# A new order of the pairs in the WKV input stage, and of the merge units behind the first tiles of the WKV stage

**Profile.** The page is one execution under the profiler, slowest core; times in us unless marked ns, Lnnn a source line. Parts: engine busy times, 40 slices in busy tenths (PEclk is TensorE's granted clock), DMA queues, the critical chain, the costliest instruction groups (busy, mean ns, idle before and its releaser), DMA issues. The chain is left out here.

```text
span 1084.9 us, 17432 instructions; the slowest of 8 cores (1063.0 to 1084.9 us)
## 1 busy us (share of the span) xinstructions
PE 831.9 (77%) x7173; PEld 589.7 (54%) x7173; DVE 617.7 (57%) x924; ACT 370.1 (34%) x560; POOL 259.3 (24%) x321
## 2 busy tenths in 40 slices
PE   5859999888688579989850848598588775758996
PEld 2437777763344347766640423464448775327884
DVE  0547888622488864878860388543006343218986
ACT  1054333112342126877760000121221211137774
POOL 0161111001356422353441039300008310000000
PEclk9879999959788889999975869799799896888998
DMA  9522222173854142554427958547441322978980
GB/s 270 195 97 79 80 95 78 39 242 101 232 211 156 63 161 73 175 168 138 131 67 258 278 174 292 178 127 254 165 118 50 90 85 80 339 294 268 330 352 19
DMA packets 86815, 179.17 MB, mean 165 GB/s; under 512 B 35664, under 2 KB 57488, under 8 KB 77776
## 3 DMA queue, kind: packets, MB, share of 16 engines
q1 hardware_dynamic: 85008, 152.89, 44.3%
q10 hardware_dynamic: 1728, 25.17, 6.2%
HBM read 159.92 MB, written 18.12 MB: 164 GB/s over the span
## 5 line engine op out<-in xcount | busy, mean ns | idle before, releaser
L293 PE MATMUL ada_ps<-ada_w,ada_wide 128*128 128x512 f32 x128 | 63.5, 656 | 25.4 <-DMA ada_w<-in_w_ada 25.4
L213 DVE TENSOR_TENSOR ff_w_lo<-fu_raw,ff_w_hi 128x2048 fp32r<-128x2048 f32 x33 | 75.4, 2292 | 11.0 <-ACT ff_w_hi L209 11.0
L136 PE MATMUL cv_ps<-h_hi,cv_w_hi 128*128 128x512 f32 x160 | 65.5, 409 | 13.1 <-POOL h_lo L428 11.8
L209 ACT ACTIVATE ff_w_hi<-fu_raw 128x2048 fp32r<-128x2048 f32 x33 | 63.2, 1917 | 17.1 <-PE ff_pu L2229 11.9
L586 DVE SCALAR_TENSOR_TENSOR cv_acc<-cv_pad,vec,cv_acc 128x512 f32<-128x512 f32 (+1 forms) x96 | 65.7, 684 | 4.0 <-POOL cv_pad L492 1.1
L136 PE MATMUL cv_ps<-h_lo,cv_w_hi 128*128 128x512 f32 x160 | 63.4, 396 | 0.0
L136 PE MATMUL cv_ps<-h_hi,cv_w_lo 128*128 128x512 f32 x160 | 63.2, 395 | 0.0
L136 PE MATMUL rw_pa<-h_hi,rw_w_hi 128*128 128x512 f32 x128 | 53.9, 421 | 8.3 <-DVE rw_w_lo L1387 8.3
L293 PEld LDWEIGHTS ada_ps<-ada_w,ada_wide 128*128 128x128 f32 x128 | 26.7, 213 | 58.7 <-issue 54.6
L1747 PE MATMUL wk_ps<-wk_ab 64*64 64x64 f32 x640 | 16.8, 275 | 51.0 <-DMA wk_ab<-scratch_chan 35.2
L136 PE MATMUL rw_pa<-h_hi,rw_w_lo 128*128 128x512 f32 x128 | 52.3, 408 | 0.0
(11 more groups left out here) (372 smaller groups left out, 2090.5 us busy)
## 6 DMA issues: line engine op xcount, KB each, us to landing
fu_raw<-in_w_gu SPq DMA_DIRECT2D x22, 1024.0 KB, 11.3
ada_w<-in_w_ada SPq DMA_DIRECT2D x8, 2048.0 KB, 14.1
wk_ring<-in_w_m ACTq DMA_DIRECT2D x8, 2048.0 KB, 10.9
rw_w<-in_w_rkv SPq DMA_DIRECT2D x8, 1664.0 KB, 8.0
cv_w_raw<-in_w_xbc SPq DMA_DIRECT2D x24, 512.0 KB, 3.5
fu_raw<-in_w_down SPq DMA_DIRECT2D x11, 1024.0 KB, 10.3
dt_z_w<-in_w_z SPq DMA_DIRECT2D x4, 2048.0 KB, 14.6
wk_ring<-in_w_ada ACTq DMA_DIRECT2D x4, 2048.0 KB, 12.8
```

Source lines behind the costliest of these rows:

```text
L136: last = pe.matmul(out, a[:, k, :], b[:, k, :], start=(k == 0 and n == 0), stop=(k == KD - 1 and n == len(terms) - 1))
L209: act.activation(hi[:, u % self.SLOTS_HI, :], self.raw[:, u % self.SLOTS_RAW, :], ACT.Copy).then_inc(self.high, 1)
L213: dve.tensor_tensor(lo[:, u % self.SLOTS_HI, :], self.raw[:, u % self.SLOTS_RAW, :], hi[:, u % self.SLOTS_HI, :].bitcast(F32), ALU.subtrac ...
L293: last = pe.matmul(self.ps[:, n % self.banks, :], self.wide[:, k, :], wt[:, k, :], start=(k == 0), stop=(k == KD - 1))
```

**Starting point.**

| what | us |
|---|---|
| kernel before, median of 3 | 1090.39 |
| the profiled execution's own time / its span (core 4, the slowest) | 1086.73 / 1084.9 |
| spans of the eight cores | 1063.0 to 1084.9 |
| PE / DVE / ACT / POOL busy, whole span | 831.9 / 617.7 / 370.1 / 259.3 |
| input stage, first projection to last store issued | 406.9 to 572.0 |
| PE busy in 425:557 of it | 119.2 of 132 |
| PE waits in it: on the low part of a weight (L1387) / on the squared k (L1316) | 8.3 / 5.3 |
| DVE, mean of one: low part of a weight L1387 / kk L1430 (two of them) / K_HAT L1435 / A_HAT L1441 / B_HAT L1444 / bonus L1448 | 1.62 / 0.55 / 0.82 / 0.81 / 0.81 / 0.27 |
| DVE, mixing of one v, start to end | 1.76 to 2.0 |
| WKV stage, first load issued / first Z product on PE | 575.9 / 697.7 |
| WKV stage, DMA share in 572:585, 585:597, 597:612 | 0.65, 0.98, 0.97 |

**Computes.**

```python
r, wlf, wlb, k, v, alf, alb, glo = jnp.split(xx, ...)          # xx = h @ w_in, mixed with its shifted neighbour
w_logit = w0 + tanh([wlf, wlb]) @ w2
decay = exp(-exp(-softplus(-w_logit) - 0.5))
a = sigmoid(a0 + [alf, alb] @ a2)
kk = to_heads(k * k_k);  kk = kk * rsqrt(sum(kk * kk, -1) + 1e-12)
k_dir = k[None] * (1 + (a - 1) * k_a)
# the recurrence, for both directions
sa = einsum(s, -kk)
s = s * decay + sa * (kk * a) + v * k
y = einsum(s, r)
bonus = sum(rh * k_mean * r_k, -1) * vh
# the merge behind it
mix = (g_m * (y_m @ w_m_out) + g_r * (y_r @ w_r_out)) @ w_o    # g_m, g_r = sigmoid(h @ w_gates)
```

**Change tried.** Three things are rearranged; nothing that is computed changes. In the input stage each step now handles the outputs of pair n, the v projection, norm and decays of pair n+1, and the r and k projections, logits and gates of pair n+2. The entries of the four-bank ring follow this order. The stores of v get semaphores of their own, and POOL, ACT and DVE wait for single readers where they waited for groups of them. In the WKV stage the first four tiles stand ahead of the first gate unit GR, and the two first weight units are asked for when the second and the fourth tile have landed.

The core of the diff (the stores, `norm` and `sum_bonus` and some waits are cut):

```diff
     SEQUENCE = [(0, x) for x in LOGITS]
-    for n in range(PAIRS):
-        SEQUENCE += [(n, "norm"), (n, "bonus")]
-        SEQUENCE += [(n + 1, x) for x in LOGITS] if n + 1 < PAIRS else []
+    for n in range(-1, PAIRS):
+        SEQUENCE += [(n, "bonus")] if n >= 0 else []
+        SEQUENCE += [(n + 1, "norm")] if n + 1 < PAIRS else []
+        SEQUENCE += [(n + 2, x) for x in LOGITS] if n + 2 < PAIRS else []
...
         @block.tensor
...
+            proj(0, 0)
+            logits(0)
+            proj(0, 1)
+            for n in range(-1, PAIRS):
+                if n >= 0:
+                    sum_bonus(n)
+                if n + 1 < PAIRS:
                     proj(n + 1, 2)
+                    norm(n + 1)
+                if n + 2 < PAIRS:
+                    proj(n + 2, 0)
+                    logits(n + 2)
+                    proj(n + 2, 1)
...
         @block.scalar
...
+            for n in range(-1, PAIRS - 1):
+                if n + 2 < PAIRS:
+                    round_up(n + 2, 1)
+                act.wait_ge(a_done, 3 * (n + 1) + 2)
+                if n >= 0:
+                    act.wait_ge(kk_done, 2 * n + 2)
+                act.activation(inv[:, :], k_[:, (n + 1) % 2, :], ACT.Square, scale=g.v("k_k")[:, n + 1:n + 2]).then_inc(sq_done, 1)
+                take(n + 1, 2)
+                inverse(n + 1)
+                decays(n + 1)
+                if n + 2 < PAIRS:
+                    take(n + 2, 0)
+                    round_up(n + 2, 2)
+                    take(n + 2, 1)
+                    gates(n + 2)
...
         @block.vector
...
+            for n in range(-1, PAIRS):
+                if n >= 0:
+                    ends = gg[:, n % 2, :].rearrange("p (c t) -> p c t", t=WC)
+                    dve.wait_ge(g_done, n + 1)
+                    dve.tensor_tensor(carry[:, n, :], ends[:, :, 0], ends[:, :, WC - 1], ALU.min).then_inc(carried, 1)
                 if n + 1 < PAIRS:
+                    scans(n + 1)
+                if n + 2 < PAIRS:
+                    low_part(n + 2, 1)
+                if n >= 0:
+                    inputs(n)
                 if n + 1 < PAIRS:
+                    mix(n + 1, 2)
+                if n >= 0:
+                    outputs(n)
+                if n + 2 < PAIRS:
+                    low_part(n + 2, 2)
+                if n + 1 < PAIRS:
+                    weigh(n + 1)
+                if n + 2 < PAIRS:
+                    mix(n + 2, 0)
+                    mix(n + 2, 1)
...
-    SEQ = pair_of(0) + [("GR", 0)] + pair_of(1) + pair_of(2) + [("GR", 1)] + pair_of(3) + pair_of(4) + [("GM", 0), ("GM", 1), ("PO", 0)]
+    SEQ = [(x, c) for x in ("NT", "KT") for c in FIRST[0:4]] + [("GR", 0)] + pair_of(2) + pair_of(3) + [("GR", 1)] + pair_of(4)
+    SEQ += [("GM", 0), ("GM", 1), ("PO", 0)]
...
-            load_unit(0)
-            load_unit(1)
+            for t in (0, 1):
+                act.wait_ge(chan_in[2 * t + 1], 16)
+                load_unit(t)
```

More of the change, by code:

```diff
@@ L1149, in phase_rwkv_in @@
     bonus_done, carried = sem("rw_bonus_done"), sem("rw_carried")
-    chan_out = [sem("rw_chan_out0"), sem("rw_chan_out1")]
-    CHAN_STORES = 5
+    chan_out, val_out = ([sem(f"rw_{n}_out{s}") for s in (0, 1)] for n in ("chan", "val"))
+    CHAN_STORES = 4
     PARTS = 3
@@ L1186, in load, with store_val @@
                 pair_w.load(sp, n)
+            def store_val(n):
+                half, j = n // (PAIRS // 2), n % (PAIRS // 2)
+                sp.wait_ge(a_done, 3 * n + 3)
+                sp.dma_start(stored.val[:, half, :, j, :].rearrange("u p t -> p u t"), tiles_of(v_[:, n % 2, :]))\
+                  .then_inc(val_out[n % 2], 16)
             def store_chan(n):
@@ L1190, in store_chan @@
                 half, j = n // (PAIRS // 2), n % (PAIRS // 2)
-                sp.wait_ge(a_done, 3 * n + 3)
-                sp.dma_start(stored.val[:, half, :, j, :].rearrange("u p t -> p u t"), tiles_of(v_[:, s, :])).then_inc(chan_out[s], 16)
+                sp.wait_ge(rhat, 2 * n + 2)
+                sp.dma_start(stored.chan_r[:, half, :, j, :].rearrange("d p t -> p d t"), r_hat[:, s, :, :]).then_inc(chan_out[s], 16)
                 for q, made in ((K_HAT, khat), (A_HAT, ahat), (B_HAT, bhat)):
@@ L1196, in store_chan @@
                       .then_inc(chan_out[s], 16)
-                sp.wait_ge(rhat, 2 * n + 2)
-                sp.dma_start(stored.chan_r[:, half, :, j, :].rearrange("d p t -> p d t"), r_hat[:, s, :, :]).then_inc(chan_out[s], 16)
+            load(2)
+            store_val(0)
             for n in range(PAIRS):
-                if n + 2 < PAIRS:
-                    load(n + 2)
+                if n + 3 < PAIRS:
+                    load(n + 3)
                 store_chan(n)
+                if n + 1 < PAIRS:
+                    store_val(n + 1)
             for s in (0, 1):
                 sp.wait_ge(chan_out[s], 16 * CHAN_STORES * PAIRS // 2)
+                sp.wait_ge(val_out[s], 16 * PAIRS // 2)
         @block.tensor
@@ L1237, in logits, with norm @@
                 last.then_inc(b_full, 1)
[L1239 to L1246, removed]
+            def norm(n):
                 free(n, "norm")
@@ L1249, in _, with sum_bonus @@
                 pe.matmul(bank(n, "norm"), g.head_ones, inv[:, :], start=True, stop=True).then_inc(b_full, 1)
-                if ahead:
-                    proj(n + 1, 1)
+            def sum_bonus(n):
                 free(n, "bonus")
@@ L1254, in _ @@
                 pe.matmul(bank(n, "bonus")[:, 0:OWN], g.head_ones, kds[:, :], start=True, stop=True).then_inc(b_full, 1)
-                if ahead:
-                    logits(n + 1)
-                    proj(n + 1, 2)
+            proj(0, 0)
[5 more added lines that the diff above has]
+                if n + 1 < PAIRS:
+                    proj(n + 1, 2)
+                    norm(n + 1)
[3 more added lines that the diff above has]
+                    proj(n + 2, 1)
         @block.scalar
@@ L1262, in take @@
                 s, dst = n % 2, (r_, k_, v_)[x]
[L1263 to L1267, removed]
+                if n >= 2:
+                    if x == 0:
+                        act.wait_ge(rhat, 2 * (n - 1))
+                        act.wait_ge(rk_done, n - 1)
+                    elif x == 1:
+                        act.wait_ge(kk_done, 2 * (n - 1))
+                        act.wait_ge(kd_done, n - 1)
+                    else:
+                        act.wait_ge(bonus_done, n - 1)
+                        act.wait_ge(val_out[s], 16 * (n // 2))
                 i, cols = 3 * n + x, OWN if x == 0 else T
@@ L1286, in gates @@
                     act.wait_ge(ahat, n - 1)
-                    act.wait_ge(khat, n - 1)
                 for m, name, dst, bias in ((0, "w", dec, "w0"), (1, "a", rate, "a0")):
@@ L1300, in gates, with inverse @@
                 last.then_inc(b_act, 1)
[L1302 to L1324, removed]
+            def inverse(n):
                 act.wait_ge(b_full, use(n, "norm") + 1)
@@ L1328, in _, with decays @@
                 act.activation(inv[:, :], inv[:, :], ACT.Exp, scale=-0.5).then_inc(root_done, 1)
[L1329 to L1336, removed]
+            def decays(n):
+                s = n % 2
+                act.wait_ge(before, n + 1)
+                if n >= 2:
+                    act.wait_ge(carried, n - 1)
+                    act.wait_ge(rhat, 2 * (n - 1))
+                act.activation(gg[:, s, :], cum[:, s, :], ACT.Exp, scale=-LOG_DECAY).then_inc(g_done, 1)
+                act.activation(dec[:, s, :], dec[:, s, :], ACT.Exp, scale=-LOG_DECAY).then_inc(gbef_done, 1)
+                act.activation(cum[:, s, :], cum[:, s, :], ACT.Exp, scale=LOG_DECAY).then_inc(ginv_done, 1)
@@ new lines, in _ @@
+            for x in (1, 2):
+                round_up(0, x)
+            for x in (0, 1):
+                take(0, x)
+            gates(0)
+            act.wait_ge(tiny_set, 1)
+            for n in range(-1, PAIRS - 1):
[13 more added lines that the diff above has]
+                    gates(n + 2)
@@ L1338, in _ @@
         @block.gpsimd
         def _(pool):
[L1340 to L1359, removed]
@@ new lines, in _ @@
+            for n in range(-1, PAIRS):
+                m, s = n + 1, (n + 1) % 2
+                if m < PAIRS:
+                    pool.wait_ge(cum_done, m + 1)
+                    pool.tensor_tensor(dec[:, s, :], cum[:, s, :], dec[:, s, :], ALU.subtract).then_inc(before, 1)
+                if n >= 0:
+                    pool.wait_ge(kk_done, 2 * n + 2)
+                    pool.tensor_tensor(rate[:, n % 2, :], rate[:, n % 2, :], kk[:, :], ALU.mult).then_inc(kk_a, 1)
+                if m < PAIRS:
+                    r, k = r_[:, s, :], k_[:, s, :]
+                    pool.wait_ge(rate_done, m + 1)
+                    pool.wait_ge(a_done, 3 * m + 2)
+                    pool.tensor_tensor(kd[:, s, 0:T], kd[:, s, 0:T], k, ALU.mult)
```

(47 more changed lines are left out.)

**Predicted.** The prediction took PE to set the input stage's pace, with the new order closing a loop through the bonus bank. It summed 1090 + 16 (input stage) - 18 (WKV stage) = 1088 us, between 1066 and 1110.

**Effect.** New time over old: 1.0429, so slower.

| | us |
|---|---|
| kernel after, median of 4 | 1139.45 (1130.75 to 1166.96) |
| kernel before, median of 4 | 1088.41 |
| ratio, after to before | 1.0429, 95% interval 1.0349 to 1.0509: slower |
| profiled execution after: own time / its span (core 2, the slowest) | 1130.75 / 1129.0 |
| spans of the eight cores | 1099.2 to 1129.0 |

The account below looks back on a forecast made before the run.

Parts of the forecast that it names:

- PE sets the pace of the stage before: Input stage: PE busy 119.2 us of 132, so at most some 12 us of PE waits can be saved.
- the ring of four banks closes a loop through the bonus: Input stage: own logits of pair n+2 need the bank freed by pair n's bonus, made behind scans of n+1.
- this loop takes 21.5 to 23 us, and costs 16 to 24: Input stage: durations give 23.2 us a pair, 21.5 to 23 with overlap; six rounds add 16 to 24 us.
- the sum: Bonus loop: projection 5.7, gates 5.9, scans 3.7, low part 1.6, inputs 2.7, v 1.9, bonus 1.1, logits 0.6: 23.2 us.
- the clock: Input stage, slow case: new idle time also lowers PE's granted clock, and the kernel ends near 1112 us.
- the tail behind the last projection: End of the input stage: the tail gets shorter by 3 us or so.
- the WKV stage wins 18 us: WKV stage: solving and Z start 15 to 20 us earlier, some given back by later units; net -18 us.
- its blocks were to be back at 28 us: WKV stage: blocks of the fourth tile's NT back near 28 us after the request.
- No change was forecast: Whole kernel: 1088 us, with a chance of 0.64 of staying within 2%.
- The odds of a slower kernel: Whole kernel: chance of 0.15 of being slower by over 2%.
- four estimates in a row: WKV stage: tiles there at some 12 us, fourth NT near 14, blocks back near 28, solving 15 to 20 earlier.

**Why the prediction was wrong.**

The main cause first: the new order closes two loops in the input stage, and either one holds it at 25.5 to 26.0 us a pair where it ran at 19.8 (the distance on PE between the own logits of two pairs following each other, the four products of 128 columns ahead of the k projection, over the last five such distances and the eight cores). The stage grew from 169.1 to 207.9 us on the mean of the cores, 38.8 of the 41.5 us that the cores lost. One loop goes through the PSUM bank of the bonus, the other through `inv`, the single SBUF tile of the squared k. With a second tile alone the stage took 208.3 us, with the bonus made earlier on DVE alone 208.4, and with both 166.2; the kernel then took 1090.34 us, ratio 0.9986 to the kernel before (0.9934 to 1.0038).

**That PE sets the pace of the stage before, and little can be won there: right.** PE was busy 119.2 of 132 us. With both loops open, the new order saved 2.9 us of the stage.

**That the ring of four banks closes a loop through the bonus: right.** The own logits of pair n+2 wait for the bonus of pair n, which stood behind the scans of pair n+1. With `inv` held twice PE waited 6.3 to 8.1 us in front of each of them until DVE had read the bonus.

**That this loop takes 21.5 to 23 us, and costs 16 to 24: the step that failed in this stage.** By itself, with `inv` held twice, it takes 26.0. In the kernel after, where both loops are closed, the norm products of the first and the eighth pair are 175.8 us apart as a mean of the cores, where they were 132.4: 43.4 us more over seven distances, 6.2 each, and the stretches ahead of and behind them are 4.6 us shorter together, which makes the 38.8. The form of the sum was right and its terms were not. With `inv` held twice, on core 4, the own logits behind a wait and the k projection took 7.8 to 9.2 us (6.3 in the sum), taking k and making the gates 4.7 (5.9), and the way from the scans to the bonus 12.5, once 14.3 (11.0). Two things were left out of the sum.

First, what the operations of DVE meet. The durations of kk and A_HAT came from places where they overlapped nothing on POOL. In the new order the making of kk runs into a subtraction of 2.4 us on POOL and took 2.28 us instead of 1.02, and A_HAT met the next one and took 2.15 instead of 0.81. That is 2.6 us a turn on the loop through the bonus; on the loop through `inv`, which does not pass A_HAT, it is the 1.26 of kk. The groups of DVE on core 4 after, for seven of the eight pairs (columns as on the page):

```profile
L1442 DVE SCALAR_TENSOR_TENSOR y_tok<-x,vec,gate_r 128x512 f32<-128x512 f32 (+1 forms) x14 | 16.0, 1179 | 0.0
L1450 DVE SCALAR_TENSOR_TENSOR rw_hat<-y_tok,rw_dec 128x640 f32<-128x640 f32 x7 | 15.1, 2154 | 0.0
...
L1475 DVE TENSOR_TENSOR carry<-y_tok 128x10 f32<-128x10 f32 x7 | 1.2, 167 | 0.0
```

The carry, ten elements wide, took 1.53 us before and 0.17 now. It had been the one that met POOL; now operations of the loops do. The first half of kk, 0.75 us long where it meets nothing, began at 519.73 and ended at 521.75, half a microsecond behind the end of POOL's operation at 521.21. The Trainium skill, SBUF — State Buffer, section SBUF: two separate sides, has VectorE and GpSimd take a shared pair of ports as an exclusive lock for a whole instruction, when VectorE has two inputs in SBUF and GpSimd reads there; the trace agrees, with the 1.26 and 1.34 us above.

Second, the clock. The prediction named it as a risk and kept it out of the sum. PE is busy 17.9 of 25 us in the kernel after, and its granted clock was 0.84, where it had been 0.86 to 1.00. What PE makes right behind its wait is what gets longer. In the kernel after it took 6.6 us from the start of the norm products to that of the own logits, as a mean of six turns of core 4, against 4.4 in the kernel with both loops open: 2.2 us a turn. With `inv` held twice the wait stands in front of the own logits, the clock behind it was 0.50 for 6 us, and the k projection took 6.8 to 8.2 us instead of 5.7.

**The second loop: not seen, and by luck hardly missing in the sum, as it is nearly as long as the first (25.6 us a turn by itself, against 26.0).** The prediction followed the banks in PSUM and no tile in SBUF. The square of k of pair n+1 goes into the tile that kk of pair n still reads; kk of n now stands behind the scans of n+1, these behind the gates, these behind the k projection, and that behind the norm of pair n, which needs its square. PE waited 7.15 us for it in nearly every turn, 49.0 us in all on the slowest core. The edge stands in the diff, as `act.wait_ge(kk_done, 2 * n + 2)` in front of the square, and opening the foreseen loop alone won nothing (208.4 us against 207.9). The Trainium skill, Perfetto Trace Analysis, section Optimization Strategy, says that the same gap repeating on the engine that should be saturated can mean too few buffers for the next tile; the trace agrees, with 7.15 us in front of one norm product after the other, down to 0.8 with a second tile.

**That the tail behind the last projection gets 3 us shorter: wrong, by a small amount.** From the end of the last projection to the end of the last store's issue it was 15.3 us as a mean of the cores and is 16.8. Only what follows the last norm product got shorter, 10.8 us instead of 13.9, and that product now waits 6.0 us for its square. With both loops open this wait is gone and the tail is 17.3 us all the same; what keeps it up is open.

**That the WKV stage wins 18 us: wrong, and by 25 us the larger miss (the input stage: 23).** The head start was to pass through the blocks of NT to the solving, and it did not. The first product did come 13 us earlier (5.5 us behind the first load instead of 18.2), and NT of the fourth tile was done near 14 us, as forecast. But its blocks were to be back at 28 us, and they were at 48. Already those of the first tile, stored 13 us earlier, had landed at 26.7 us as against 26.6. The first two weight units, which had landed before the first store was issued (594.4 against 597.0 on core 4), now ran beside these stores. The later blocks stand on SP behind the load of the fifth tile, which waits for KT of the first, and four stores took up to 9.9 us to issue. Solving started 1.4 us earlier (47.6 instead of 49.0). Storing all the blocks first and asking them back 11 us earlier did not help: then the fifth tile came late, and solving started at 49.5 us.

At the same time the gate products moved back, the second of them, GR1, from 49 to 63 us, and the stage took 327.4 us instead of 320.4. This part alone made the kernel 1.0037 (0.9990 to 1.0085), the input part alone 1.0306 (1.0210 to 1.0401). The 7 us appear behind the first product of the merge, PO0, which was done at 105.9 instead of 105.2 us. The product Z of the second tile started at 123.8 instead of 118.1, and that is most of them. It needs small loads of the solved blocks, which SP issues at about the time when ACT asks for two more units of 2 MB. Where each of the first eight had landed within 5 us, this product started at 109 to 115 us, and where some had not, at 114 to 135. The first was so on 7 of 16 cores traced with the old order of the WKV stage (two kernels), and on 6 of 48 with the new one (six kernels). No run moved these loads or units alone, so this cause is read from the traces and not shown, and so is that the two 2 MB units slow the stores of the blocks.

No change was forecast by setting 16 us lost against 18 won. It was 38.8 lost, and 7 more in place of the 18 won. The odds of a slower kernel stood at 0.15, although a closed loop had been found by reading the order alone, while the gain against it rested on four estimates in a row.

**What to carry to other kernels.**

When a software pipeline is stretched by one step, list every tile and bank that is held too few times, and for each the path from its release round to its next use; the longest path is the turn, and opening one of two equal loops wins nothing (208 us with either open, 166 with both). Take the durations of such a path from where the operations will stand, with what they will then meet: here 22 us on paper were 26. An earlier start at the head of a chain is worth only what its last wait gives back: 13 us of the first product became 1.4 at the start of solving.

**What was not expected of the hardware.**

- DVE operations that met one of POOL's grew by nearly what was left of it: A_HAT from 0.81 to 2.15 us with 1.47 left, kk from 1.02 to 2.28 with 1.48 left, while carry, which had met it before, fell from 1.53 to 0.17 us.
- Sixteen stores of 32 KB took 22.1 us to issue on SP while two transfers of 2 MB ran from ACT's queue; the first four of the kernel after, begun as the first of these was asked for, took 2.2 us, and the next four 9.9.
- The input stage repeats within 2 us over the eight cores (207.2 to 209.0), and the WKV stage of the same program spreads over 19 (319.5 to 338.7), so the latter has the larger part in which core is the slowest.
